# Loads for the second scan placed in the first scan, and gate tiles computed in other steps

## The edit

- The ring of buffers for k gets four places instead of three, and the fourth load of k is issued in the SSD forward part.
- The first outer chunk of v is loaded there too, into a part of the gate buffer that no tile has been written to yet.
- The decay weights of the mLSTM for chunks 1 and 0 are loaded there, into slots of the SSD's ring of decays whose steps are done (the ring is now allocated for both scans). Those of chunk 2 are loaded in the mLSTM states, as before, into slots 1 and 2.
- The mLSTM states' own loads run in another order: k and v of a chunk together, then the initial state, then the weights.
- Gate tiles are computed in other steps: 0 to 4 in the SSD forward part, 5 to 7 in the mLSTM states, 8 to 11 in the mLSTM forward part. Loads, high halves, low halves and results out move with them, and so does the sigmoid over the first gate tiles (from the start of the mLSTM states to the end of the SSD forward part).

```diff
@@ -127,7 +127,7 @@
-RING, OUT_RING, XC_RING, K_RING, V_RING, UP_RING = 4, 3, 3, 3, 3, 4
+RING, OUT_RING, XC_RING, K_RING, V_RING, UP_RING = 4, 3, 3, 4, 3, 4
@@ -203,11 +203,18 @@
                 nc, "mix_x_in", "mix_hi", "mix_lo", "mix_done", "mix_used")
+            lines = scan.enter_context(nc.sbuf_tensor("decays", [P, S_RING, 2 * HG * C], F32))
             ml = {"kc": branch[:, 1, :, :].rearrange("p i t -> p (i t)")[:, 0:K_RING * 4 * C].rearrange(
...
                   "kc_in": open_sems(nc, *[f"kc_in{i}" for i in range(K_RING)]),
-                  "v_in": open_sems(nc, *[f"v_in{i}" for i in range(NC + V_RING)])}
+                  "v_in": open_sems(nc, *[f"v_in{i}" for i in range(NC + V_RING + 1)]),
+                  "wm_in": open_sems(nc, *[f"wm_in{i}" for i in range(NC)]),
+                  "dk": lines[:, :, :].rearrange("p r (d h t) -> p r d h t", d=2, h=HG),
+                  "wm0": lines[:, 0, 0:2 * MH * SEL].rearrange("p (j t) -> p j t", j=2 * MH),
+                  "wm": [lines[:, r:r + 2, :].rearrange("p r (j t) -> p (r j) t", t=C) for r in (3, 1)],
+                  "v_first": ahead["gate_s"][:, :, :].rearrange("p i t -> p (i t)")[:, KD * M - D:].rearrange(
+                      "p (h x) -> p h x", h=MH)}
             ml["c0_in"], = open_sems(nc, "c0_in")
@@ -1343,20 +1350,20 @@
              "s2": ctx.enter_context(nc.sbuf_tensor("s_chunk2", [P, 512], F32)),
-             "dk": ctx.enter_context(nc.sbuf_tensor("decays", [P, S_RING, 2, HG, C], F32)),
+             "dk": ml["dk"],
              "dk0": ctx.enter_context(nc.sbuf_tensor("decays0", [P, SG, 2, HG, SEL], F32)),
...
             nc, "z_in", "f_d_in", "f_xdt_ready", "f_xd_ready", "f_xw_ready")
-        f["dk0_in"], f["below0"], f["below"], f["exp_done"], f["cm_ready"] = open_sems(
-            nc, "dk0_in", "f_below0", "f_below", "f_exp_done", "cm_ready")
+        f["below"], f["exp_done"], f["cm_ready"] = open_sems(nc, "f_below", "f_exp_done", "cm_ready")
         opened = len(OPEN)
+        f["dk0_in"], f["below0"] = open_sems(nc, "dk0_in", "f_below0")
         ssd_states(nc, a, k, g, scr, o, x, b, snap, sf, f, early, mix)
...
         clear_sems(nc, opened)
-        ssd_forward(nc, a, k, g, scr, x, b, snap, sf, f, branch, ml, mix)
+        ssd_forward(nc, a, k, g, scr, x, b, snap, sf, f, branch, ml, early, mix)
...
@@ -1738,8 +1745,13 @@
                 load_v_chunk(sp, scr, ml, n)
-
-        MIX_LOADS, MIX_LOWS = {5: (2, 3)}, {1: 0, 3: 1, 7: 2, 9: 3}
+            sp.wait_ge(early["rows_in"], 16 * ROW_DMAS)
+            sp.wait_ge(y_done, SG + S_RING)
+            load_weights(sp, scr, ml, 1)
+            sp.wait_ge(y_done, SG + S_RING + 1)
+            load_weights(sp, scr, ml, 0)
+
+        MIX_LOADS, MIX_LOWS = {5: (2, 3)}, {1: 0, 3: 1, 7: 2, 9: 3, 13: 4, 15: 5}
@@ -1758,8 +1770,8 @@
                     load_mix_tile(pool, a, mix, j)
-            load_mix_tile(pool, a, mix, 4)
-            load_mix_tile(pool, a, mix, 5)
+            for j in range(4, 7):
+                load_mix_tile(pool, a, mix, j)
@@ -1788,8 +1800,8 @@
             FILL = {2: ((0, 0),), 3: ((0, 1),), 4: ((0, 2),), 5: ((0, 3), (1, 0), (1, 1), (1, 2), (1, 3)),
-                    10: ((2, 0),), 11: ((2, 1),), 12: ((2, 2),), 13: ((2, 3),), 14: ((3, 0),), 15: ((3, 1),),
-                    16: ((3, 2), (3, 3))}
+                    9: ((2, 0), (2, 1)), 10: ((2, 2), (2, 3)), 11: ((3, 0), (3, 1)), 12: ((3, 2), (3, 3)),
+                    15: ((4, 0), (4, 1)), 16: ((4, 2), (4, 3))}
             scores(0)
@@ -1859,8 +1871,8 @@
                 decays_exp(act, g, f, u)
-                if u > S_EARLY:
-                    mix_high(act, mix, u - S_EARLY + 1)
+                if u == S_EARLY + 1:
+                    mix_high(act, mix, 3)
                 if u == S_EARLY:
@@ -1868,9 +1880,14 @@
                     mix_out(act, mix, gacc, 1)
+                    mix_high(act, mix, 2)
             mix_out(act, mix, gacc, 2)
...
             mix_out(act, mix, gacc, 3)
+            act.wait_ge(mix["used"], 4)
+            act.activation(mix["gate"][0][:, KEPT:KD, :], mix["gate"][0][:, KEPT:KD, :], ACT.Sigmoid)
+            mix_high(act, mix, 5)
+            mix_out(act, mix, gacc, 4)
@@ -1991,9 +2008,19 @@
     c = STATE_ORDER[n]
-    dst = ml["v"][:, c, :, 0:DV] if c < NC else ml["vr"][:, (c - NC) % V_RING, :, :]
+    dst = ml["v"][:, c, :, 0:DV] if c < NC else outer_v(ml, c - NC)
     sp.dma_start(dst, scr["v"][c].rearrange("p (h x) -> p h x", h=MH)).then_inc(
-        ml["v_in"][c if c < NC else NC + (c - NC) % V_RING], 16)
+        ml["v_in"][c] if c < NC else outer_v_in(ml, c - NC), 16)
+
+
+def outer_v(ml, j):
+
+    return ml["vr"][:, (j - 1) % V_RING, :, :] if j else ml["v_first"]
+
+
+def outer_v_in(ml, j):
+
+    return ml["v_in"][NC + (1 + (j - 1) % V_RING if j else 0)]
@@ -2007,14 +2034,14 @@
     rows = scr["rows"][c][2 * SH:, :]
-    dst = f["wm"][:, c - 1, :, :] if c else f["wm0"][:, :, :]
+    dst = f["wm"][c - 1] if c else f["wm0"]
     sp.dma_start(dst, spread(rows.unsqueeze(0), [P, 2 * MH, queries(c)])).then_inc(f["wm_in"][c], 16)
...
     c, j = w // 4, MH * (w % 2) + 4 * (w % 4 // 2)
-    return f["wm"][:, c - 1, j:j + 4, :] if c else f["wm0"][:, j:j + 4, :]
+    return f["wm"][c - 1][:, j:j + 4, :] if c else f["wm0"][:, j:j + 4, :]
@@ -2052,9 +2079,7 @@
              "og": ctx.enter_context(nc.sbuf_tensor("og", [P, KD, M], F32)),
-             "wm": ctx.enter_context(nc.sbuf_tensor("wm_m", [P, NC - 1, 2 * MH, C], F32)),
-             "wm0": ctx.enter_context(nc.sbuf_tensor("wm0_m", [P, 2 * MH, SEL], F32)),
-             "wm_in": open_sems(nc, *[f"wm_in{i}" for i in range(NC)]),
+             "wm": ml["wm"], "wm0": ml["wm0"], "wm_in": ml["wm_in"],
              "selq": ctx.enter_context(nc.sbuf_tensor("selq", [48, 8, P], F32)),
@@ -2093,26 +2118,19 @@
                 load_k(sp, scr, ml, n)
-                if n >= NC + V_RING:
+                if n > NC + V_RING:
                     sp.wait_ge(vo_ready, n - NC - V_RING + 1)
-                    load_v_chunk(sp, scr, ml, n)
-
-            next_kv(3)
-            load_v_chunk(sp, scr, ml, NC)
+                load_v_chunk(sp, scr, ml, n)
+
             next_kv(4)
-            for n in range(NC + 1, NC + V_RING):
-                load_v_chunk(sp, scr, ml, n)
-            sp.dma_start(ml["c0"][:, :, :, :], a["s_ml"]).then_inc(ml["c0_in"], 16)
-            sp.wait_ge(early["rows_in"], 16 * ROW_DMAS)
-            load_weights(sp, scr, f, 0)
-            load_weights(sp, scr, f, 1)
             next_kv(5)
             next_kv(6)
+            sp.dma_start(ml["c0"][:, :, :, :], a["s_ml"]).then_inc(ml["c0_in"], 16)
             load_weights(sp, scr, f, 2)
             next_kv(7)
+            next_kv(8)
             for c in range(2):
                 load_qk(sp, scr, f, c)
-            next_kv(8)
             sp.wait_ge(st_used, 2)
@@ -2159,27 +2177,36 @@
             turn(1)
+            mix_part(pe, mix, gacc, 5, 0)
+            mix_part(pe, mix, gacc, 5, 1)
             chunk_sum(0)
+            mix_part(pe, mix, gacc, 5, 2)
             chunk_sum(1)
             turn(2)
+            mix_part(pe, mix, gacc, 5, 3)
             chunk_sum(2)
             turn(3)
-            FILL = {0: ((4, 0), (4, 1)), 1: ((4, 2),), 2: ((4, 3),), 3: ((5, 0),), 4: ((5, 1), (5, 2)), 5: ((5, 3),)}
+            FILL = {1: ((6, 0), (6, 1)), 2: ((6, 2),), 3: ((6, 3),), 4: ((7, 0),), 5: ((7, 1),)}
             for j in range(NO):
...
                 outer_sum(j)
+            mix_part(pe, mix, gacc, 7, 2)
+            mix_part(pe, mix, gacc, 7, 3)
...
         def _(act):
-            act.activation(mix["gate"][0][:, KEPT:KD, :], mix["gate"][0][:, KEPT:KD, :], ACT.Sigmoid)
             for n, c in enumerate(STATE_ORDER):
+                if n == 2:
+                    mix_high(act, mix, 6)
                 if n == 4:
-                    mix_high(act, mix, 5)
-                if n == 7:
-                    mix_out(act, mix, gacc, 4)
+                    mix_out(act, mix, gacc, 5)
+                if n == 6:
+                    mix_high(act, mix, 7)
+                if n == 8:
+                    mix_out(act, mix, gacc, 6)
                 act.wait_ge(tr_done, n + 1)
@@ -2195,8 +2222,8 @@
                     weights_exp(act, g, f, n)
-            mix_high(act, mix, 6)
-            mix_out(act, mix, gacc, 5)
+            mix_high(act, mix, 8)
+            mix_out(act, mix, gacc, 7)
@@ -2209,32 +2236,34 @@
-            load_mix_tile(pool, a, mix, 6)
+            load_mix_tile(pool, a, mix, 7)
+            load_mix_tile(pool, a, mix, 8)
             pool.wait_ge(v_in[1], 16)
...
             link = Chain(dve, chain)
-            mix_low(dve, mix, 4)
+            weights0_below(dve, g, f, link)
             for n in range(len(CHUNK_SUMS)):
...
                 m.then_inc(st_used, 1)
-            weights0_below(dve, g, f, link)
             for j in range(NO):
-                dve.wait_ge(v_in[NC + j % V_RING], 16 * (j // V_RING + 1))
```

(26 more changed lines are left out.)

## The computation

```python
def mixer(u, lp, ssd_s0, ml_C0, ml_n0, ml_m0):
    proj = u @ lp['w_in']
    z, xbc, dt_raw, q, k, v, o, i_raw, f_raw, gates = _split(proj, IN_SPLITS)
    ...
    y_f, s_f = ssd_chunked(xs, dt[:, :, 0], A[0], Bm, Cm, ssd_s0[:, 0])
    ...
    y_ssd = y @ lp['w_o_ssd']
    h_f, C_f, n_f, m_f = mlstm_chunked(q, k, v, ig[:, :, 0], fg[:, :, 0],
                                       ml_C0[:, 0], ml_n0[:, 0], ml_m0[:, 0])
    ...
    y_ml = hm @ lp['w_o_ml']
    g_ssd, g_ml = _split(gates, (D_MODEL, D_MODEL))
    out = (jax.nn.sigmoid(g_ssd) * y_ssd + jax.nn.sigmoid(g_ml) * y_ml) @ lp['w_out']
```

## Baseline

| | before |
|---|---|
| median of 3 runs | 1038.84 us |
| profiled execution | 1035.18 us, span of its slowest core 1033.2 us |
| TensorE busy | 897.8 us (87%) |
| VectorE busy | 556.9 us (54%) |
| ScalarE busy | 436.1 us (42%) |
| stretch 599.0 to 620.6 us, mLSTM states, first half | TensorE busy 10.64 of 21.60 us, DMA share 0.82 |
| stretch 620.6 to 640.0 us, mLSTM states, second half | TensorE busy 17.41 of 19.40 us, DMA share 0.93 |
| stretch 680.0 to 700.0 us, mLSTM forward | TensorE busy 17.01, VectorE 18.37 of 20.00 us |
| stretch 720.0 to 735.0 us, its end and the start of the output projection | TensorE busy 8.21 of 15.00 us |

### Its profile

One profiled execution on the slowest core, in us unless ns is written; L12 is line 12 of the kernel. 1 busy time (PEld: TensorE's weight loads), 2 busy tenths in 40 slices (PEclk: granted clock), 3 DMA queues, 4 the chain that ended last, 5 costly groups with the idle time before them and its releaser, 6 DMA issues. The chain is left out here.

```text
span 1033.2 us, 14582 instructions; the slowest of 8 cores (1025.5 to 1033.2 us)
## 1 busy us (share of the span) xinstructions
PE 897.8 (87%) x5612; PEld 787.3 (76%) x5612; DVE 556.9 (54%) x951; ACT 436.1 (42%) x852; POOL 166.8 (16%) x195
## 2 busy tenths in 40 slices
PE   3689999988999999998758968786897968999995
PEld 1278999978989998887437857675797867898883
DVE  2534367673223340100447734597558579999983
ACT  4353332222136541211461327445654465656551
POOL 0300000000000320111512030101354301111110
PEclk9799999989999999999979788798898989999996
DMA  8743455454465679131972467302454246665610
GB/s 264 258 122 99 157 168 144 138 172 146 154 223 171 191 215 185 53 119 52 266 259 84 113 182 231 127 22 70 156 207 148 78 158 209 207 220 191 216 66 24
DMA packets 65893, 161.74 MB, mean 157 GB/s; under 512 B 6368, under 2 KB 31120, under 8 KB 64928
## 3 DMA queue, kind: packets, MB, share of 16 engines
q1 hardware_dynamic: 58000, 131.87, 41.8%
q0 software_dynamic: 7824, 28.94, 8.3%
HBM read 139.88 MB, written 20.91 MB: 156 GB/s over the span
## 5 line engine op out<-in xcount | busy, mean ns | idle before, releaser
L1083 DVE TENSOR_TENSOR wl<-raw,wh 128x1024 fp32r<-128x1024 f32 x46 | 56.3, 1225 | 162.5 <-ACT wh L967 162.4
L288 PE MATMUL acc<-uh,wh 128*128 128x402 f32 (+3 forms) x520 | 137.4, 329 | 2.7 <-issue 2.7
L288 PE MATMUL acc<-ul,wh 128*128 128x402 f32 (+3 forms) x520 | 135.2, 325 | 0.0
L288 PE MATMUL acc<-uh,wl 128*128 128x402 f32 (+3 forms) x520 | 135.1, 325 | 0.0
L288 PEld LDWEIGHTS acc<-uh,wh 128*128 128x128 f32 x520 | 96.9, 192 | 17.3 <-issue 17.0
L288 PEld LDWEIGHTS acc<-ul,wh 128*128 128x128 f32 x520 | 97.8, 191 | 0.0
L288 PEld LDWEIGHTS acc<-uh,wl 128*128 128x128 f32 x520 | 97.6, 191 | 0.0
L967 ACT ACTIVATE wh<-raw 128x1024 fp32r<-128x1024 f32 x46 | 48.6, 1059 | 102.0 <-DMA raw<-in_w_in_ch 96.3
L2799 PE MATMUL acc_o<-a_hi,wh_o 128*128 128x274 f32 x192 | 60.0, 312 | 12.5 <-DVE a_lo L2842 8.0
L3196 DVE SCALAR_TENSOR_TENSOR y<-gp,par,y 128x128 f32<-128x128 f32 (+1 forms) x176 | 64.9, 368 | 6.9 <-ACT gp L3108 1.4
L2799 PE MATMUL acc_o<-a_hi,wl_o 128*128 128x274 f32 x192 | 58.0, 302 | 0.0
(11 more groups left out here) (438 smaller groups left out, 2055.6 us busy)
## 6 DMA issues: line engine op xcount, KB each, us to landing
raw_u<-in_w_up SPq DMA_DIRECT2D x44, 512.0 KB, 5.1
raw<-in_w_in_ch SPq DMA_DIRECT2D x41, 512.0 KB, 6.3
raw<-in_w_ada SPq DMA_DIRECT2D x38, 512.0 KB, 6.7
raw<-in_w_o SPq DMA_DIRECT2D x24, 512.0 KB, 3.6
raw_d<-in_w_down SPq DMA_DIRECT2D x22, 512.0 KB, 5.3
mix_raw<-in_w_in_ch POOLq DMA_DIRECT2D x12, 512.0 KB, 4.2
scr_xbc<-branch POOLq DMA_DIRECT2D x10, 576.0 KB, 7.9
raw<-scr_xbc SPq DMA_DIRECT2D x9, 640.0 KB, 9.2
```

The costliest lines, as they stand in the source:

```text
L288: ins = pe.matmul(acc[:, bank, 0:n], w, act[:, kt, t0:t0 + n], start=(kt == 0 and s), stop=(last_k and e))
L1083: dve.tensor_tensor(lo, w, hi.bitcast(F32), ALU.subtract).then_inc(lo_done, 1)
```

## On the chip

The kernel now needs 1.3% less time.

The changed kernel takes 1024.81 us (median of 5 runs, 1022.72 to 1027.04) against 1038.84 us before. The ratio is 0.987, with a 95% interval of 0.985 to 0.989: 14 us, or 1.3%, faster, so within 2%. Forecast were 1022 us and 1013 to 1032 us. The two profiled executions took 1035.18 and 1024.81 us. Some executions of each kernel are slower, with a lower granted clock on the cores of one die; the ratios and their intervals are of the others alone, while the times of whole kernels given with the experiments are medians of all.

The account below looks back on a forecast made before the run. It took TensorE to bound the stretch as a whole, waiting for data in the mLSTM states and for gates at the mLSTM forward part's end. Terms -9 + 1.5 - 9 - 0.5 = -17 us gave 1022 us, range 1013 to 1032 us.

Parts of the forecast that it names:

- -9 us in the mLSTM states: mLSTM states: 1.9 MB of loads leave, waits vanish or shrink, a third gate tile is added; 9 us off.
- +1.5 in the SSD forward part: SSD forward part: one gate tile more, where VectorE often sets the pace, adds 1.5 us.
- -9 at the end of the mLSTM forward part: End of mLSTM forward part: with tiles 10 and 11 in steps 15 and 16, last transposes run 9 us earlier.
- -0.5 for two low halves fewer: VectorE's stream: two low halves fewer give about 1 us, partly in the mLSTM forward part; summed as -0.5.
- the first wait: mLSTM states: TensorE's 6.63 us wait for VectorE at the first outer sum should vanish.
- the others: mLSTM states: TensorE's remaining waits, including 3.86 us before the next block, shrink by 3 to 4 us.
- although it could have weighted v: mLSTM states: VectorE stands 6.77 us at the weights of chunk 0 when it could have weighted v.
- the time at which the data are there: End of mLSTM forward part: normalised data ready at 716.5 us before; last transposes could run at about 718 us.
- The range and the chances: Whole kernel: 1013 to 1032 us; faster by over 2% 0.30, within 2% 0.68, slower by over 2% 0.02.

## Review

### Why the prediction was right, and where its terms missed

The prediction gave 1022 us (1013 to 1032) from four terms: -9 us in the mLSTM states, +1.5 in the SSD forward part, -9 at the end of the mLSTM forward part and -0.5 for two low halves fewer. The kernel took 1024.81 us, 14 us less than before. The parts of the two profiles moved by -8.7 us (45.8 to 37.1), +3.2 (69.9 to 73.1) and -6.9 (84.1 to 77.2), in sum -12.4; what is behind them moved by -0.3. Two terms were mis-sized, both too hopeful, by 1.7 and 2.6 us. The parts account for 12.7 of the 14 us; the rest is less than executions of one kernel differ by (1022.72 to 1027.04 us after the change).

**The main cause** is twofold, and each half was measured by itself. With the loads alone moved, the mLSTM states fell from 45.8 to 36.0 us and nothing else changed. With the gate tiles alone moved, the states stayed at 46.6 us, the mLSTM forward part fell from 84.1 to 77.3 us, and the SSD forward part rose from 69.9 to 73.1 us. So the loads of 1.9 MB gave the states 9.8 us, and the gate tiles gave the mLSTM forward part 6.9 us. What the third tile in the states costs is not settled: with it they took 37.1 us after the change and 36.1 us where only the last two tiles were put back late, against 36.0 us without it. In the SSD forward part a late low half is the cost: the part took 73.1 us with it, 69.9 before the change.

**States: right in size, and right on the first wait.** The step was that TensorE's wait of 6.63 us for weighted v vanishes and that the others shrink by 3 to 4 us. The first wait went to 1.04 us (from 4.6 to 8.0 us over the eight cores to 1.0 on each). The others shrank by 2.3 us on TensorE: 2.16 to 1.37 us for k, 1.58 us to nothing at the start, where quarters of a gate tile stand now, and 3.86 to 3.92 us at the end. Another part came as forecast from the clock: it was 0.80 over this block before and 0.99 after, and TensorE was busy 29.77 us in place of 31.50, with a gate tile more. One remark of the prediction was misleading: that VectorE stood at the weights of chunk 0 "although it could have weighted v". With the clamp put behind two chunks of v in the kernel before, and no load moved, the stage still took 44.9 us; the wait moved to k (7.3 us on core 0), at a DMA share of 0.94. The page "DMA: Bandwidth & Descriptors" of the Trainium skill ("Two DMAs through the same engine are not ordered") says that within one queue of one DMA engine descriptors start in order, though they needn't finish so; this trace agrees as far as it goes: k, issued 3.7 us behind the weights, held TensorE until 623.8 us. Whether the volume, the order in that queue or the fourth buffer for k weighs most isn't settled, since the run with the loads alone changed all three. The volume that landed in the block fell by less than 1.9 MB, from 9.96 to 8.69 MB on the two profiled cores, as one load of a gate tile more stands in it.

**SSD forward part: right in sign, too small (1.5 forecast, 3.2 measured).** The forecast priced a tile. With the low half of the added tile made one step earlier, in a gap of 2.33 us that VectorE had, the part took 69.2 us with the tile in it, no more than before without it (69.9 us, 68.6 to 70.6 over the cores). The tile there takes the place of idle time: TensorE's wait at the end of the block went from 2.58 to 1.12 us. What cost 3.9 us (73.1 against 69.2) was the place of that low half: it stood behind three other operations of VectorE, TensorE waited 3.19 us for it, ahead of transposes that needed nothing of it, and worked through most of the rest at the lower level of the clock. From 596.9 to 603.8 us the granted clock was 0.56; in the run with the earlier low half it was 1.00 from 591.3 us to the end of the part, on core 4.

**End of the mLSTM forward part: right in mechanism, too large (9.5 forecast with the two low halves fewer, 6.9 measured).** The step was that the last transposes stand behind tiles 10 and 11 and can run when the normalised data are there. With these two tiles late again in the changed kernel, the part took 84.0 us, so the whole gain is theirs, and none is that of two tiles fewer. The term that was mis-sized is the time at which the data are there: it was taken from the trace before, 68.5 us behind the block's first matmul on core 2, with up to 1 us of gain. After the change they came at 70.9 us on core 5. Over all eight cores the mean is 69.3 us before and 70.7 us after, 1.4 us later. The two low halves fewer shortened nothing: three stand ahead of VectorE's last sum of squares in both kernels, and the next one, before, stood where VectorE would have waited for ScalarE. VectorE paces the steps up to there: its last product with the decay weights begins 53.1 us behind the first matmul before and 52.8 us after.

Of this, 0.9 us is there on every core and lies in the final chain, from the last but one normalisation to the last: 12.2 us before, 13.1 or 13.2 us after. In it two operations of VectorE took 2.2 and 2.1 us in place of 1.2, where one did before (2.18 us):

```profile
701.82 2.20 DVE L2608 TENSOR_TENSOR sqm<-hb,den 128x1024 f32<-128x1024 f32 x1
704.17 2.09 DVE L2615 TENSOR_TENSOR hs<-hs,sqm 128x1024 f32<-128x1024 f32 x1
```

```profile
700.77 4.41 POOL L2362 TENSOR_TENSOR branch<-branch,og 128x512 f32<-128x512 f32 x2 [12.38 <-ACT branch L2513]
```

These are timelines of VectorE and GpSimd after the change. GpSimd's two products ran from 700.77 to 705.18 us. Before, they ran from 709.72 to 713.29 us, behind the issue of a gate load, and met one such operation of VectorE. The cause was read from the coincidence only; no run took it away. The page "SBUF — State Buffer" ("SBUF: two separate sides") of the Trainium skill says that a VectorE operation with two inputs from SBUF and a GpSimd operation that reads SBUF lock each other out of a shared pair of ports; the slow operations here have two such inputs, which agrees.

The other 0.4 us is in the mean start of the last but one normalisation, 55.9 us before and 56.3 us after; its cause is open. On the two profiled cores alone this start is 1.4 us later (55.1 and 56.5 us), but five of the eight cores before had it at 56.4 or 56.5 us too. A candidate is the clock. Steps 11 and 12 had lost their gate quarters, TensorE stood 4.0 us in step 10, and the clock behind it fell to 0.50 to 0.78, where it had been 1.00 on all cores; VectorE then waited for ScalarE 3.08 us on seven cores and 2.24 us on one, in place of 1.32. With two quarters back in each of these steps the clock was 1.00 on three of the four cores that can be read, and the wait 1.32 us on two of them, but the part's length, 75.2 to 77.6 us, does not show that time comes back. The page "TensorE: Matmul & The Clock Gate" (Part 1) of the Trainium skill says that the throttled state is the default and that activity releases it; the trace agrees, with 0.51 on core 5 behind the idle time and 1.00 on core 0 with the quarters back. Last, the way from the last transposes to the first matmul of the next block took 5.0 us before and 5.6 us after, with the last four transposes at 1.06 us for 0.60.

**The range and the chances** fit: 0.68 stood on a change within 2%, and it was 1.3%.

### What to carry to other kernels

Price filler work by the wait that it leaves in front of the critical instruction and not by its own length: with a gate tile of 24 matmuls more a part stayed as long as before where the tile's halves were ready (69.2 us for 69.9), and got 3.2 us longer where its low half came late, since the transposes stood behind it in TensorE's fixed order. Where work is taken out of an engine that another one paces, nothing was gained here, and TensorE's clock fell behind the idle time. Compare all cores before a shift of 1 us is given a cause: two profiled cores alone showed 1.4 us where the mean of eight showed 0.4. And when a wait names an engine which itself waits for a load, ask for the state of the queue first: putting that engine's work in another order only handed the wait to the next load.

### What the runs showed of the hardware that was not expected

The two products of VectorE beside GpSimd's products were slower by 1.0 and 0.9 us (2.20 and 2.09 us against 1.22). The clamp of the weights of chunk 0, a VectorE operation with one input of 128x288, took 1.90 us after the change, where it began 0.31 us behind the start of a product of GpSimd that ran for 2.04 us, and 0.31 us before, where GpSimd stood idle. One idle time of 4.01 us of TensorE was followed by a granted clock of 0.50 to 0.78 over the next 8.8 us on the eight cores after the change, and the same stretch with two quarters in each of two steps had 1.00 on three of four cores and 0.88 on the fourth.
